# Moving the weight buffers of a two-block transformer kernel by 32 bytes: 192 in place of 224 bytes (modulo 256) from the split activations

## The chip, the cores and the metric

The kernel runs on one core of a Trainium2 chip. The metric is device time in microseconds for one execution; lower is better. Times without another word are medians of several executions, and a profiled execution has its own time.

## The reference

Two different two-layer blocks run one after the other on 256 tokens of width 1024, in fp32. The core of both, cut down:

```python
def first_block(...):
    for l in range(2):
        x = x + 0.5 * swiglu(rmsnorm(x, ffn1_norm[l]), w_ffn1_in[l], w_ffn1_out[l])   # 1024 -> 2*2816 -> 1024
        u = rmsnorm(x, mix_norm[l])
        c_q, c_kv, k_r, hq, hf, hi, hgate, mq, gates = split_sizes(u @ w_in[l], IN_SPLITS)
        merged = g0 * (mla(...) @ w_o_mla[l]) + g1 * (hgrn2(...) @ w_o_hg[l]) + g2 * (memory(...) @ w_o_mem[l])
        x = x + merged @ w_out[l]
        x = x + 0.5 * swiglu(rmsnorm(x, ffn2_norm[l]), w_ffn2_in[l], w_ffn2_out[l])
    return rmsnorm(x, final_norm)

def second_block(...):
    for i in range(2):
        h = h + 0.5 * swiglu_2(rms_norm(h, ...), ffn1_wi[i], ffn1_wo[i])
        ya, yb, yc = diff_attention(...), nsa_attention(...), swa_sink_attention(...)   # from n @ w_in[i]
        h = h + (s(ga) * (ya @ w_branch[i, 0]) + s(gb) * (yb @ w_branch[i, 1]) + s(gc) * (yc @ w_branch[i, 2])) @ w_out[i]
        h = h + 0.5 * swiglu_2(rms_norm(h, ...), ffn2_wi[i], ffn2_wo[i])
        h = h + s(rms_norm(h, ...) @ w_ple_gate[i]) * (p[i] @ w_ple[i])
    return rms_norm(h, final_norm)
```

There are eight feed-forwards of the shape 1024 to 5632 to 1024, and they hold most of the matmuls.

## The kernel before

Activations lie transposed: 128 partitions hold features, and the free dimension holds 8 tiles of 256 tokens (X, U). Weights stream through in slabs of at most 128 x 2048 words (8 KB per partition, 1 MB), each used once. A slab lands in a buffer RAW by a transfer of the sync queue.

Most products are made from split operands. A matrix a is cut into a high part (fp32r, a copy of a by ScalarE) and a low part (a less the high part, by VectorE), and a product is the sum of three fp32r matmuls: high x high, low x high and high x low. For the weights these parts are WH and WL; WL overwrites RAW at the same address. For the activations they are UH and UL (normed x), HH and HL (hidden layer of a feed-forward), MH and ML (merged branches), OTH and OTL, NAH and NAL, MEMH and MEML (outputs and memory of branches). One pass of fp32r works on a stationary tile of 128 x 128 and a moving one of 128 x 256. Some products, left unsplit, read RAW and U or REGION in fp32, and appear as two matmuls each.

Eight places hold slabs. Places 0 to 2 (BASE) are buffers of their own: RAW0/WL0, WH0, RAW1/WL1, and so on. Places 3 to 7 (OVERLAYS) lie inside one large buffer, REGION, at word offsets 11312, 15408, 19504, 0 and 4096, in stages where that part is free; HH, HL, MH, ML and the other split activations lie in REGION too. A planner (Plan.slab) gives each slab the place that came free first among those that its stage may use: feed-forwards use places 0 to 5 or 0 to 4, the input projections of the mixers 0 to 2 and 6, 7. The sync queue waits until the last product that reads a place is done and then issues the next load into it.

On TensorE the first matrix of a feed-forward is the loop at L1070: per slab and side, eight high weights against UH, eight low weights against UH, eight high weights against UL. It is opened by L1006, L1010 and L1014 (product_first's like is L994), which wait tile by tile for UH and UL; then L1041, L1043 and at times L1046 and L1051 sum squares for the norm in fp32. The second matrix is the loop at L1091: for each of 8 or 6 tiles WH x HH, WL x HH, WH x HL. All other products go through the helper whose matmul is L963; for split operands its order is WH x high, WH x low, WL x high. "Token" products have it the other way about, with the activations stationary and the weights moving. WH is made at L1520 on ScalarE, WL at L1908 on VectorE.

The helper apart(name, residue) sets where buffers begin: it adds an unused pad so that the next buffer begins at a given number of bytes, modulo 256, from the point line, which is where UL ends and, since X, U, UH and UL are 8192 bytes each, where UH and UL begin too, modulo 256:

```python
        line = nc.sbuf_base % LINE
        def apart(name, residue):
            gap = (line + residue - (nc.sbuf_base + 31) // 32 * 32) % LINE
            if gap:
                sb(name, [P, gap // 4])
        for i in BASE:
            apart(f"LOW_PAD{i}", LOW_AT[i])
            ...
            apart(f"HIGH_PAD{i}", HIGH_AT[i])
        ...
        apart("REGION_PAD", REGION_AT)
```

The order in SBUF is: constants (2135 words), vectors (778 words), X, U, UH, UL, LOW_PAD0, RAW0, WH0, RAW1, WH1, RAW2, WH2, small tensors, REGION_PAD, REGION, ROWS.

Of the kernel before, what the change touches and what calls it, by code (L numbers as in the profile page):

```python
# [66 lines left out]
PLACES = len(BASE) + len(OVERLAYS)  # L67
PARTS = (8, 8, 6)
LINE = 256
LOW_AT, HIGH_AT, REGION_AT = (224, 224, 224), (224, 224, 224), 32  # L70


C_Q, C_KV, C_KR, C_HQ, C_HF, C_HI, C_HG, C_MQ, C_GATE = 0, 384, 640, 672, 1184, 1696, 2208, 2720, 3232
# [2543 lines left out]
```

## Time and profile before

| | |
|---|---|
| median of 3 executions | 2764.62 us (2764.57 to 2770.87) |
| profiled execution | 2762.26 us, of which the span from first to last instruction is 2760.5 |
| TensorE matmul busy | 2703.6 us, 98% of the span, 21936 matmuls |
| VectorE busy | 1837.9 us, 67% |
| ScalarE busy | 1301.2 us, 47% |
| GpSimd busy | 71.8 us, 3% |
| DMA | 474.68 MB, mean 172 GB/s |

Matmuls are pipelined: one takes 280 ns from start to end, but the next starts 113 to 120 ns after it. So the mean duration of one tells nothing about the pace; the length of an undisturbed piece of work over its count does.

### The profile page before, as it was taken

The numbers are of one execution on the slowest core, as the hardware profiler recorded it, in microseconds if no ns is written. First come the engines' busy times: TensorE is split into PE (matmuls) and PEld (weight loads), VectorE is DVE, ScalarE is ACT, GpSimd is POOL, SyncE is SP. The second block draws the span as 40 slices with busy tenths as digits, with TensorE's granted clock in tenths as the row PEclk, the third lists the DMA queues.
The fourth block names the chain that finished last, engine by engine and source line by source line (L and its number), as shares of the span: only waits on it lengthen the run. The fifth ranks groups of instructions, "written<-read, shape, count | busy, mean of one in ns | idle before, by whom it ended". The sixth has DMA issues, their size and how long they took to land.

```text
span 2760.5 us, 51012 instructions
## 1 busy us (share of the span) xinstructions
PE 2703.6 (98%) x21936; PEld 2601.8 (94%) x21936; DVE 1837.9 (67%) x3012; ACT 1301.2 (47%) x1864; POOL 71.8 (3%) x66
## 2 busy tenths in 40 slices
PE   8999999999999999999999999999999999999998
PEld 8999899999999989999999998799999999889998
DVE  5677676666666866766666657766666664676665
ACT  5445544444444555444444335444464433454443
POOL 0000100000000010000000001100000000110000
PEclk9999999999999999999999999999999999999999
DMA  7554466556555455555565753455555556444553
GB/s 264 183 168 138 138 174 201 184 180 202 184 184 156 138 168 174 177 184 179 189 205 172 208 156 116 120 173 194 185 170 192 178 184 175 130 108 164 192 187 104
DMA packets 481376, 474.68 MB, mean 172 GB/s; under 512 B 47104, under 2 KB 464512, under 8 KB 481024
## 3 DMA queue, kind: packets, MB, share of 16 engines
q1 hardware_dynamic: 477568, 460.93, 52.6%
q0 software_dynamic: 3584, 10.49, 1.4%
q8 instruction: 174, 2.85, 0.4%
q14 instruction: 50, 0.41, 0.0%
HBM read 465.09 MB, written 6.29 MB: 171 GB/s over the span
## 4 chain that ended last, share of the span: by engine, by line
PE 89%; DVE 5%; ACT 3%; DMA 1%; issue 1%; SPq 0%; DVEq 0%; ACTq 0%
PE ps L1070 34%; PE ps L963 32%; PE ps L1091 16%; PE ps L1132 2%; DVE WL L1908 1%; PE ps L1213 1%; PE ps L1177 1%; ACT WH L1520 1%; PE ps L1006 1%; PE ps L1010 1%; PE ps L1014 1%; DMA RAW<-in_w_in 1%; PE ps L1027 0%; ACT REGION L1587 0%; PE ps L994 0%
## 5 line engine op out<-in xcount | busy, mean ns | idle before, releaser
L1908 DVE TENSOR_TENSOR WL<-RAW,WH 128x2048 fp32r<-128x2048 f32 (+2 forms) x390 | 871.7, 2241 | 435.9 <-ACT WH L1520 434.2
L1520 ACT ACTIVATE WH<-RAW 128x2048 fp32r<-128x2048 f32 (+2 forms) x398 | 737.2, 1865 | 156.6 <-DMA RAW<-in_w_in 82.0
L1091 PE MATMUL ps<-HL,WH 128*128 128x256 f32 x1408 | 391.4, 278 | 0.0
L1091 PE MATMUL ps<-HH,WL 128*128 128x256 f32 x1408 | 390.8, 278 | 0.0
L1091 PE MATMUL ps<-HH,WH 128*128 128x256 f32 x1408 | 390.8, 278 | 0.0
L963 PE MATMUL ps<-UH,WH 128*128 128x256 f32 x1328 | 380.1, 286 | 2.5 <-DVE WL L1908 2.5
L1070 PE MATMUL ps<-UH,WH 128*128 128x256 f32 x2688 | 371.0, 280 | 0.8 <-DVE WL L1908 0.8
L963 PE MATMUL ps<-UL,WH 128*128 128x256 f32 x1328 | 371.7, 280 | 0.0
L963 PE MATMUL ps<-UH,WL 128*128 128x256 f32 x1328 | 371.3, 280 | 0.0
L1070 PE MATMUL ps<-UH,WL 128*128 128x256 f32 x2688 | 368.7, 280 | 0.0
L1070 PE MATMUL ps<-UL,WH 128*128 128x256 f32 x2688 | 368.7, 280 | 0.0
L1070 PEld LDWEIGHTS ps<-UH,WH 128*128 128x128 f32 x2688 | 338.0, 188 | 1.9 <-DVE WL L1908 1.0
L1070 PEld LDWEIGHTS ps<-UL,WH 128*128 128x128 f32 x2688 | 337.5, 188 | 0.0
L1070 PEld LDWEIGHTS ps<-UH,WL 128*128 128x128 f32 x2688 | 337.4, 188 | 0.0
L1091 PEld LDWEIGHTS ps<-HH,WL 128*128 128x128 f32 x1408 | 264.8, 188 | 0.0
L1091 PEld LDWEIGHTS ps<-HL,WH 128*128 128x128 f32 x1408 | 264.5, 188 | 0.0
L1091 PEld LDWEIGHTS ps<-HH,WH 128*128 128x128 f32 x1408 | 264.2, 188 | 0.0
L963 PEld LDWEIGHTS ps<-UH,WH 128*128 128x128 f32 x1328 | 250.2, 188 | 11.3 <-issue 5.6
L963 PEld LDWEIGHTS ps<-UL,WH 128*128 128x128 f32 x1328 | 250.4, 189 | 0.7 <-issue 0.5
L963 PEld LDWEIGHTS ps<-UH,WL 128*128 128x128 f32 x1328 | 250.2, 188 | 0.0
L1537 ACT ACTIVATE HH<-U 128x256 fp32r<-128x256 f32 x176 | 66.4, 420 | 272.0 <-DVE U L1969 272.0
L1524 ACT ACTIVATE UH<-X,vec_sb 128x256 fp32r<-128x256 f32 x104 | 51.4, 507 | 252.0 <-DVE X L1898 252.0
(335 smaller groups left out, 3610.2 us busy)
## 6 DMA issues: line engine op xcount, KB each, us to landing
RAW<-in_w_ffn_in SPq DMA_DIRECT2D x88, 1024.0 KB, 5.0
RAW<-in_ffn_wi SPq DMA_DIRECT2D x88, 1024.0 KB, 4.9
RAW<-in_w_in SPq DMA_DIRECT2D x86, 1024.0 KB, 5.3
RAW<-in_w_ffn_out SPq DMA_DIRECT2D x32, 1024.0 KB, 5.0
RAW<-in_ffn_wo SPq DMA_DIRECT2D x32, 1024.0 KB, 5.1
RAW<-in_w_out SPq DMA_DIRECT2D x16, 1024.0 KB, 5.2
RAW<-in_w_ffn_out SPq DMA_DIRECT2D x16, 768.0 KB, 4.4
RAW<-in_ffn_wo SPq DMA_DIRECT2D x16, 768.0 KB, 4.3
```

What stands on the lines that cost most here:

```text
L963: last = nc.tensor.matmul(o, a, b, start=i == 0, stop=i == len(terms) - 1)
L1006: nc.tensor.matmul(bank(n + side, 0, T), wh[:, k, side * P:(side + 1) * P], UH[:, k, :], start=k == 0, stop=False)
L1010: nc.tensor.matmul(bank(n + side, 0, T), wl[:, k, side * P:(side + 1) * P], UH[:, k, :], start=False, stop=False)
L1014: last = nc.tensor.matmul(bank(n + side, 0, T), wh[:, k, side * P:(side + 1) * P], UL[:, k, :], start=False, stop=k == DK - 1)
L1070: last = nc.tensor.matmul(bank(n, 0, T), a[:, k, side * P:(side + 1) * P], b[:, k, :], start=i == 0 and k == 0, stop=i == 2 and k == DK - 1)
L1091: last = nc.tensor.matmul(bank(n + side, 0, T), a[:, k, side * P:(side + 1) * P], b[:, k0 + k, :], start=k0 + k == 0 and a is wh and b is ...
L1132: last = nc.tensor.matmul(bank(n, 0, T), slot(s, DK, 256)[:, k, m * P:(m + 1) * P], MRG[:, k, :], start=k == 0, stop=k == DK - 1)
L1177: last = nc.tensor.transpose(dst, src, ident)
L1520: nc.scalar.activation(split_ap(s, part_high(s)), raw_ap(s), ACT.Copy).then_inc(weights_high, 1)
L1524: nc.scalar.activation(UH[:, m, :], X[:, m, :], ACT.Copy, scale=gain[:, m:m + 1]).then_inc(u_high, 1)
L1537: nc.scalar.activation(HH[:, i, :], HF[:, i % 2, :], ACT.Copy).then_inc(hidden_high, 1)
L1908: v_.tensor_tensor(split_ap(s, part_low(s)), raw_ap(s), split_ap(s, part_high(s)).bitcast(FP), ALU.subtract)\
```

## The change

Three tuples of residues change, and nothing else. For the buffers of places 0 to 2 the target falls from 224 to 192, for REGION from 32 to 0.

```diff
 PARTS = (8, 8, 6)
 LINE = 256
-LOW_AT, HIGH_AT, REGION_AT = (224, 224, 224), (224, 224, 224), 32
+LOW_AT, HIGH_AT, REGION_AT = (192, 192, 192), (192, 192, 192), 0
```

## Rows read from the trace of the kernel before

**Rows 1.** The page: busy time, DMA queue, and the chain's shares by engine.

```profile
PE 2703.6 (98%) x21936; PEld 2601.8 (94%) x21936; DVE 1837.9 (67%) x3012; ACT 1301.2 (47%) x1864; POOL 71.8 (3%) x66
...
q1 hardware_dynamic: 477568, 460.93, 52.6%
...
PE 89%; DVE 5%; ACT 3%; DMA 1%; issue 1%; SPq 0%; DVEq 0%; ACTq 0%
```

**Rows 2.** Chain in order of time: start us, us, what and how many.

```profile
20.45 117.60 PE ps L1070 x1008
138.05 36.76 PE ps L1091 x312
...
620.16 59.84 PE ps L1091 x528
...
804.09 44.90 PE ps L1091 x396
...
1287.33 62.19 PE ps L1091 x528
1368.80 107.95 PE ps L1070 x912
1476.75 44.90 PE ps L1091 x396
...
2175.24 62.20 PE ps L1091 x528
```

**Rows 3.** The same, clipped to stretches of MEMH, place 6/7, MH, OTH, W7 moving.

```profile
411.21 8.40 PE ps L963 x70
...
221.19 11.48 PE ps L963 x97
...
1154.67 8.48 PE ps L963 x72
...
392.70 9.99 PE ps L963 x84
...
249.59 2.92 PE ps L963 x25
```

**Rows 4.** Groups by form: names, shapes, count, busy us, mean ns, idle before.

```profile
L963 PE MATMUL ps<-UH,WH 128*128 128x256 f32 x1328 | 380.1, 286 | 2.5 <-DVE WL L1908 2.5
...
L1070 PE MATMUL ps<-UH,WH 128*128 128x256 f32 x2688 | 371.0, 280 | 0.8 <-DVE WL L1908 0.8
...
L963 PE MATMUL ps<-REGION,RAW 128*128 128x256 f32 x552 | 121.5, 380 | 3.1 <-DVE REGION L2111 3.1
L963 PE MATMUL ps<-U,RAW 128*128 128x256 f32 x416 | 95.9, 384 | 0.0
...
L963 PE MATMUL ps<-WH,UH 128*128 128x256 f32 x160 | 45.7, 286 | 0.1
```

**Rows 5.** DMA issues, KB each, median us to landing: whole span, then 227 to 234.

```profile
RAW<-in_w_ffn_in SPq DMA_DIRECT2D x88, 1024.0 KB, 5.0
...
RAW<-in_w_in SPq DMA_DIRECT2D x86, 1024.0 KB, 5.3
...
RAW<-in_w_in SPq DMA_DIRECT2D x2, 1024.0 KB, 5.4
```

**Rows 6.** First feed-forward by stretches (PE, PEld, DVE, ACT, POOL, clock, DMA), and its slab work.

```profile
20.45:138.05 117.60, 117.60 (x1010) 117.60 (x1010) 77.04 (x105) 59.22 (x69) 0.00 (x0) 1.00 0.62 205
502.55:620.16 117.61, 117.61 (x1011) 117.61 (x1010) 76.40 (x104) 57.16 (x67) 0.00 (x0) 1.00 0.57 186
...
L1908 DVE TENSOR_TENSOR WL<-RAW,WH 128x2048 fp32r<-128x2048 f32 x22 | 50.4, 2293 | 41.0 <-ACT WH L1520 41.0
...
L1520 ACT ACTIVATE WH<-RAW 128x2048 fp32r<-128x2048 f32 x22 | 41.8, 1902 | 3.7 <-DMA RAW<-in_w_ffn_in 3.7
```

**Rows 7.** Chain in order of time: its longest pieces of DMA.

```profile
850.01 9.26 DMA RAW<-in_w_in
...
1522.08 6.80 DMA RAW<-in_w_in
```

**Rows 8.** Timeline of TensorE at three entries after fp32 work: start us, us, what.

```profile
382.20 0.28 PE L963 MATMUL ps<-UL,WH 128*128 128x256 f32 x1
...
382.78 0.28 PE L963 MATMUL ps<-UH,WH 128*128 128x256 f32 x1
...
386.39 0.28 PE L963 MATMUL ps<-UL,WH 128*128 128x256 f32 x1
...
386.98 0.28 PE L963 MATMUL ps<-UH,WH 128*128 128x256 f32 x1
...
484.74 0.28 PE L963 MATMUL ps<-ML,WH 128*128 128x256 f32 x1
484.86 0.28 PE L963 MATMUL ps<-MH,WL 128*128 128x256 f32 x1
484.98 0.28 PE L963 MATMUL ps<-MH,WH 128*128 128x256 f32 x1
485.09 0.28 PE L963 MATMUL ps<-ML,WH 128*128 128x256 f32 x1
485.21 0.28 PE L963 MATMUL ps<-MH,WL 128*128 128x256 f32 x1
485.33 0.28 PE L963 MATMUL ps<-MH,WH 128*128 128x256 f32 x1
```

## Prediction

> **What bounds the kernel now.** I read the page's shares first. TensorE is busy for 98% of the span, and 89% of the chain of waits is TensorE; VectorE is busy for 67%, ScalarE for 47%, the transfers take 52.6% of the 16 DMA engines [rows 1]. [...] The kernel's time is therefore the number of matmuls times the pace at which they follow each other, plus about a tenth of seams between stages. The next view is the chain in order of time, because it gives that pace: a piece names a start, a length and a count of matmuls. The reader should divide. In the first matrix of a feed-forward (L1070) seven of eight pieces are 117.6 us for 1008 matmuls, 116.7 ns each (the first stands for them); the eighth, at 1368.80, has 107.95 us for 912, 118.4 ns [rows 2]. In the second matrix (L1091) the same shape of matmul has two paces: 59.84 or 44.90 us for 528 or 396 is 113.3 ns (five of the eight feed-forwards), and 62.20 us for 528 and 36.76 for 312 is 117.8 ns (the other three) [rows 2]. Nothing lies between, and a pace once taken holds for the whole stage.
>
> **What the bytes say.** [...] The constants are 2135 words wide and the vectors 778; with what stands ahead of them, UH and UL begin at 32 (modulo 256). The weight buffers of places 0 to 5 begin at 0 before the change, HH, HL, MH, ML, OTH, and the weights of places 6 and 7 at 64, MEMH, MEML, NAH, NAL and OTL at 0. I define the distance as start of the stationary operand less start of the moving one. It is 224 for UH and UL against places 0 to 5, 192 for HH and HL, 32 for UH against places 6 and 7, 192 for MH and ML, 0 for MEMH and NAH. The paces sort by it: distance 0 takes 120.0 ns (8.40 us for 70), distance 32 takes 118.4 (11.48 for 97), 192 with MH takes 117.8 (8.48 for 72), OTH and OTL, a mixture of 192 and 0, take 118.9 (9.99 for 84), and with W of place 7 moving against a stationary UH, distance 224 again, 116.8 (2.92 for 25) [rows 3]. The cases show that pace and distance go together in this trace; that one makes the other is my reading.
>
> **What the change moves.** LOW_PAD0 becomes 32 bytes shorter, HIGH_PAD stays absent, and the region's target falls by the same 32, so that everything from RAW0 on slides down by 32 as one block, ROWS too. No instruction, wait or order changes. Two things inside the block keep their distance: HH and HL (192), MH, ML, OTH, OTL, MEMH, NAH. Only pairs with one operand outside the block (U, UH, UL, X, the constants) change. The diff's summary says that all weight buffers come to 192; that holds for places 0 to 5. For places 6 and 7, which start at the region's residue, the distance from UH goes from 32 to 0.
>
> **The terms, part by part.** The counts are those of the rows by form [rows 4]; of L963's 1328 times three matmuls on UH and UL 672 use places 6 and 7 (28 products of 24), and of the 160 times three with the weights moving 384 do, counted by the plan's places.
> (a) L1070, 3 x 2688 = 8064 matmuls, 224 to 192. The trace has two prices for 192: 113.3 ns and 117.8. That is -3.34 x 8064 = -26.9 us or +1.14 x 8064 = +9.2 us, all of it on the chain.
> (b) L963 on places 0 to 5, 3312 matmuls, and the openings (L1006, L1010, L1014, L994), 576: -13.0 us or +4.4 us by the same two prices.
> (c) Places 6 and 7: 672 x (120.0 - 118.4) = +1.1 us, and 384 with the distance going from 224 to 0, x 3.2 ns = +1.2 us. The 96 token matmuls of places 0 to 5 go to distance 64, which no row has: between 113.3 and 120.0 against 118.4, so -0.5 to +0.2 us, taken as nothing.
> (d) L1091 keeps its distance. It follows L1070 without a gap and holds its pace to the end, so I expect it to hold what L1070 has by then. If L1070 comes in at 117.8, the five second matrices now at 113.3 lose 62.20 - 59.84 = 2.36 us each, +11.8 us; if at 113.3, the three at 117.8 gain 7.1 us.
> (e) The fp32 matmuls on RAW have a mean of 380 ns with REGION moving (mostly distance 192) and 384 with U (224) [rows 4]; none of them gains more than 416 x 4 ns = 1.7 us, and the records of one include its waits. I take nothing.
> (f) Transfers. The weights' destination goes from 0 to 224 modulo 256. No row has a destination at 224. Loads of 1 MB land 5.0 to 5.3 us after issue [rows 5]; the two that go to places 6 and 7 at 227 and 233 us, at 64, land in 5.4 [rows 5]. The feed-forwards have cover: a slab is used for 5.6 us, the split work on it is 1.90 us of ScalarE and 2.29 of VectorE, and DMA is busy for 0.57 to 0.62 of the stage [rows 6]. On the chain DMA is 1%, with 9.26 and 6.80 us as its longest pieces at the seams [rows 7]. Ends: 0, and a fifth of 1% of 2760 us, +5.5 us. I take +1, since the loads at 64 are nearest.
> VectorE and ScalarE keep their work; the 2.5 us in which TensorE waits for WL [rows 4] would grow a little if it ran at 113.3, since each slab would be used up 0.16 us sooner (48 x 3.34 ns), against a cover of whole slabs.
>
> [...]
>
> **Which of the two paces.** Into 192 the trace has these entries. From a running L1070 the pace became 113.3 in five and 117.8 in three [rows 2]. After fp32 work, with a gap at the switch, MH came in at 117.8 from its first intervals (0.59 us for five) [rows 8], in all four layers; the OTH mixture [rows 3] never was near the 115.5 that two at 113.3 and one at 120 would give. After the change L1070 is entered as MH is, from the fp32 sums of the norm. One thing speaks for the other side. After such a switch UH doesn't always begin alike: from the second matmul on, five intervals take 0.58 us in one gate of an attention (382.20 to 382.78) and 0.59 in the next [rows 8]; five at 113.3 would be 0.57. The rows are rounded to 10 ns, so this is a hint, but an entry may fall either way.
>
> **The cases.**
> 1. Nearly all stretches at 117.8 (none to two of eight feed-forwards at 113.3): all at 117.8 is 9.2 + 4.4 + 2.3 + 11.8 + 1 = +28.7 us. Each feed-forward at 113.3 takes off 4.5 + 2.36 = 6.9. I take one: +22, that is 2762.3 + 22 = 2784 us. That is slower. The nearest rows, MH's, speak for it. Chance 0.46.
> 2. Nearly all at 113.3: -26.9 - 13.0 + 2.3 - 7.1 + 1 = -43.7, 2719 us; with two feed-forwards left at 117.8 it is 2732. For it: five of eight entries of L1091. This is the case on the other side. It decides from three feed-forwards at 113.3 on, where the sum crosses zero if a third of (b) is at 113.3 too. Chance 0.22.
> 3. A mixture, three to five at 113.3: with three +28.7 - 20.7 - 6.5 = +1.5, 2764; with five +28.7 - 34.5 - 10.9 = -16.7, 2746. Chance 0.24, a good half of it within 0.3%.
> 4. The distance does nothing, and the two paces of L1091 come from something else (its order of wh, wl, wh): 2762 to 2768 with the transfers. Against it: MH and MEMH have one and the same order of operands and differ by 2.2 ns. Chance 0.08.
>
> The profiled run took 2762.26 us around a span of 2760.5; the median is 2764.62, one run took 2770.87. One feed-forward that changes its pace is 2.4 to 6.9 us, so such a spread is what this reading expects. I make the sum against the profiled run.
>
> **Numbers.** Forecast 2784 us. The range goes from 2728 to 2796: below it only the end of case 2 with at most one at 117.8 is left out, above it case 1's end with the upper bound of (f). The likeliest case's own range is 2772 to 2796. About 0.3% (8 us) is what a measurement can tell from no change. Slower by more: case 1 and a little of 3, 0.49. Faster by more: case 2 and nearly half of 3, 0.31. Within: 0.20.
>
> **What would show it.** L1070's pieces on the chain: 118.7 us for 1008 at the one pace, 114.3 at the other; any other length breaks the two prices. L1091 behind each must have its pace; if it doesn't, (d) is wrong. L963 on places 6 and 7 must read 120.0. MH, MEMH and OTH must stand at 117.8, 120.0 and 118.9. Loads must still land in 5.0 to 5.6 us. If L1070 stays at 116.7, the cause is not the distance.

## The result and the profile after

The changed kernel takes 2775.45 us (median of 17 executions, 2764.87 to 2783.10), the kernel before 2764.05 (17 executions beside them, 2760.14 to 2770.87). The ratio is 1.0043, with a 95% interval of 1.0034 to 1.0052: 0.4% slower. (The ratios and intervals here are estimated over the executions of both kernels; they are not the quotient of the two medians.) The profiled execution took 2775.34 us, with a span of 2773.6 against 2760.5. Its mean granted clock was 0.997 against 0.996, so the clock doesn't explain a loss.

The page first: busy time, the hardware DMA queue, and the chain's shares by engine.

```profile
PE 2711.2 (98%) x21936; PEld 2608.6 (94%) x21936; DVE 1837.1 (66%) x3012; ACT 1301.0 (47%) x1864; POOL 72.8 (3%) x66
...
q1 hardware_dynamic: 477568, 460.93, 53.6%
...
PE 87%; DVE 6%; ACT 3%; DMA 2%; issue 1%; SPq 0%; DVEq 0%; ACTq 0%
```

Against [rows 1], the same 21936 matmuls; the transfers take 53.6% where they took 52.6, and on the chain DMA has 2% in place of 1, VectorE 6 in place of 5. The chain in order of time (start us, us, what and how many) answers to [rows 2]:

```profile
20.86 118.72 PE ps L1070 x1008
139.59 62.20 PE ps L1091 x528
505.65 118.72 PE ps L1070 x1008
624.37 62.19 PE ps L1091 x528
693.08 114.24 PE ps L1070 x1008
807.32 44.89 PE ps L1091 x396
1175.51 114.24 PE ps L1070 x1008
1289.76 57.81 PE ps L1091 x510
1368.81 108.06 PE ps L1070 x912
1476.88 62.20 PE ps L1091 x528
```

118.72 us for 1008 is 117.8 ns a matmul, 114.24 is 113.3. Nothing is at 116.7 any more. Two of the eight L1070 stretches run at 113.3, five at 117.8, and the one at 1368.81 is again interrupted. Each L1091 has the level of the L1070 ahead of it: 57.81 for 510 and 44.89 for 396 are 113.3, 62.20 for 528 is 117.8. Before, five of the eight L1091 stretches had 113.3; now two have.

One more clip of the same view, places 6 and 7 from 223 us on, whose distance from UH went from 32 to 0 (118.4 ns in [rows 3]):

```profile
223.15 11.40 PE ps L963 x95
```

That is 120.0 ns, as MEMH had it at distance 0 in [rows 3].

To see where the 13.1 us of the profiled spans went, I add up three parts of each trace: the eight L1070 stretches and the eight L1091 stretches, each from the start of its first matmul to the start of its last, and the rest. The eight steps from the last matmul of L1070 to the first of L1091, 0.9 us together in each trace, are in none of the three.

```
                              L1070    L1091    the rest    span
before                        943.8    484.9    1330.9      2760.5
after                         942.8    491.9    1338.0      2773.6
distance 192, landing at 0    951.7    496.5    1330.9      2780.1
distance 224, landing at 224  943.7    484.9    1336.3      2765.8
```

The first two lines are the result: -1.0 us in L1070, +7.0 in L1091, +7.1 in the rest. The last two are the first and the ninth experiment, which split the rest.

### The profile page after: what moved, and what is told of

It reads as the page before. It is cut to its first block, busy times and chain, and to the rows that moved or that the text cites. A ratio compares the mean times of both kernels' runs of the same rounds, so it can differ in the third digit from the quotient of the medians.

```text
span 2773.6 us, 51012 instructions
## 1 busy us (share of the span) xinstructions
PE 2711.2 (98%) x21936; PEld 2608.6 (94%) x21936; DVE 1837.1 (66%) x3012; ACT 1301.0 (47%) x1864; POOL 72.8 (3%) x66
## 3 DMA queue, kind: packets, MB, share of 16 engines
q1 hardware_dynamic: 477568, 460.93, 53.6%
## 4 chain that ended last, share of the span: by engine, by line
PE 87%; DVE 6%; ACT 3%; DMA 2%; issue 1%; SPq 0%; DVEq 0%; ACTq 0%
PE ps L1070 34%; PE ps L963 29%; PE ps L1091 17%; PE ps L1132 2%; DVE WL L1908 2%; DMA RAW<-in_w_in 1%; PE ps L1213 1%; ACT WH L1520 1%; PE ps L1177 1%; PE ps L1010 1%; PE ps L1014 1%; PE ps L1006 1%; ACT REGION L1587 0%; DMA RAW<-in_w_branch 0%; PE ps L994 0%
## 5 line engine op out<-in xcount | busy, mean ns | idle before, releaser
L1091 PE MATMUL ps<-HH,WH 128*128 128x256 f32 x1408 | 392.8, 279 | 0.0
L1091 PE MATMUL ps<-HH,WL 128*128 128x256 f32 x1408 | 391.8, 278 | 0.0
L1091 PE MATMUL ps<-HL,WH 128*128 128x256 f32 x1408 | 391.8, 278 | 0.0
L963 PE MATMUL ps<-UH,WH 128*128 128x256 f32 x1328 | 379.5, 286 | 4.8 <-DVE WL L1908 4.7
L963 PE MATMUL ps<-UH,WL 128*128 128x256 f32 x1328 | 371.1, 279 | 0.0
L1070 PE MATMUL ps<-UH,WH 128*128 128x256 f32 x2688 | 369.9, 279 | 1.1 <-DVE WL L1908 1.1
L963 PE MATMUL ps<-UL,WH 128*128 128x256 f32 x1328 | 371.0, 279 | 0.0
L1070 PE MATMUL ps<-UH,WL 128*128 128x256 f32 x2688 | 368.0, 278 | 0.0
L1070 PE MATMUL ps<-UL,WH 128*128 128x256 f32 x2688 | 367.5, 278 | 0.0
L1070 PEld LDWEIGHTS ps<-UH,WH 128*128 128x128 f32 x2688 | 337.7, 188 | 2.0 <-DVE WL L1908 1.3
L1070 PEld LDWEIGHTS ps<-UH,WL 128*128 128x128 f32 x2688 | 337.2, 188 | 0.0
L1070 PEld LDWEIGHTS ps<-UL,WH 128*128 128x128 f32 x2688 | 337.2, 188 | 0.0
L1091 PEld LDWEIGHTS ps<-HL,WH 128*128 128x128 f32 x1408 | 264.6, 188 | 0.0
L1091 PEld LDWEIGHTS ps<-HH,WH 128*128 128x128 f32 x1408 | 264.3, 188 | 0.0
L1091 PEld LDWEIGHTS ps<-HH,WL 128*128 128x128 f32 x1408 | 263.6, 187 | 0.0
L963 PEld LDWEIGHTS ps<-UH,WH 128*128 128x128 f32 x1328 | 249.9, 188 | 14.0 <-DVE WL L1908 8.0
L963 PEld LDWEIGHTS ps<-UL,WH 128*128 128x128 f32 x1328 | 250.0, 188 | 0.7 <-issue 0.5
L963 PEld LDWEIGHTS ps<-UH,WL 128*128 128x128 f32 x1328 | 250.0, 188 | 0.0
```

The costliest lines, as they stand in the source:

```text
L963: last = nc.tensor.matmul(o, a, b, start=i == 0, stop=i == len(terms) - 1)
L1070: last = nc.tensor.matmul(bank(n, 0, T), a[:, k, side * P:(side + 1) * P], b[:, k, :], start=i == 0 and k == 0, stop=i == 2 and k == DK - 1)
L1091: last = nc.tensor.matmul(bank(n + side, 0, T), a[:, k, side * P:(side + 1) * P], b[:, k0 + k, :], start=k0 + k == 0 and a is wh and b is ...
```

## The experiments

All kernels compute the whole reference. A median of the kernel before, from the same chip, stands beside each ("against"). Of every kernel one execution was traced. The comments in the diffs are mine, and lines that repeat an earlier diff are left out.

**One: the same distance with another landing place.** The whole block from X on moves up by 32 bytes, so that the weights keep 192 from UH and land at 0 modulo 256.

```diff
+        sb("FRONT_PAD", [P, 8])
         X = sb("X", [P, DK, T])
         U = sb("U", [P, DK, T])
```

> A pad of 32 bytes ahead of X moves everything from X on up by 32 bytes: the distance of the weights from UH is 192 as in the changed kernel, but the weights begin at 0 modulo 256 again, as before the change. Theory (distance sets the pace): paces of the changed kernel, only 113.3 and 117.8 ns in L1070 and L1091, 120.0 on places 6 and 7; time within 2764 to 2785. Rival (the destination of the transfers): as before the change, L1070 at 116.7 ns and 2764 us. Loads of 1 MB for the feed-forwards should land in 5.0 us against 5.1 after the change if the destination matters at all.

It took 2767.68 us (2750.25 to 2784.09, 10 executions) against 2764.80, ratio 1.0005 (0.9982 to 1.0028). The added line shifts line numbers by one: L1071 here is L1070, L1092 is L1091. Chain in order of time, then DMA issues (KB each, us to landing), then the queue's share:

```profile
503.53 118.72 PE ps L1071 x1008
622.25 62.19 PE ps L1092 x528
690.95 118.72 PE ps L1071 x1008
...
RAW<-in_w_ffn_in SPq DMA_DIRECT2D x88, 1024.0 KB, 5.0
...
RAW<-in_w_in SPq DMA_DIRECT2D x86, 1024.0 KB, 5.3
...
q1 hardware_dynamic: 477568, 460.93, 52.1%
```

The levels are those of distance 192 alone, though every start address of the weights is that of the kernel before: 116.7 is gone from the feed-forwards. So the absolute address of the weights doesn't set the pace. Nor does that of UH: it begins at 32 (modulo 256) in the kernels before and after, which differ in pace, and at 32 and 64 in the changed kernel and this one, which have the same levels. In this execution none of the eight feed-forwards had 113.3. With the 6.9 us that one is worth (4.5 in L1070, 2.4 in L1091), 2750.25 to 2784.09 is as wide as zero to five of them; I infer that the same program draws them anew at each execution, as only one was traced. And the rest is 1330.9 us again, as before the change, with landings of 5.0 and 5.3 us, where the changed kernel had 5.1 and 5.6.

**Two to four: other distances.** Each sets three numbers so that the block slides and HH stays at 192. The diff is against the kernel before.

```diff
-LOW_AT, HIGH_AT, REGION_AT = (224, 224, 224), (224, 224, 224), 32
+LOW_AT, HIGH_AT, REGION_AT = (160, 160, 160), (160, 160, 160), 224   # two
+LOW_AT, HIGH_AT, REGION_AT = (128, 128, 128), (128, 128, 128), 192   # three
+LOW_AT, HIGH_AT, REGION_AT = (64, 64, 64), (64, 64, 64), 128         # four
```

> Weights 160 bytes (modulo 256) from the split activations, REGION moved along so that HH stays at 192. No row has this distance. Theory: L1070 takes a pace of its own, between 113.3 and 120.0 ns, the same in all eight feed-forwards or one of two levels, and L1091 keeps its two levels. If the penalty falls steadily from 120.0 at 0 over 116.7 at 224, 160 gives 113.3 throughout: 26.9 us less in L1070, about 2725 us. Rival (distance is not the cause): 2764 us and 116.7.

> Weights 128 bytes from the split activations, the farthest there is modulo 256; places 6 and 7 at 192. Theory: 113.3 ns throughout L1070, 2720 to 2730 us, if nearness is what costs; between 2725 and 2785 otherwise. Rival (distance is not the cause): 2764 us.

> Weights 64 bytes from the split activations; places 6 and 7 at 128. In the changed kernel the few token products at 64 go at 113.3 ns. Theory: L1070 at 113.3 throughout, 2720 to 2730 us. Rival (two levels at every distance but 0, the entry decides): some feed-forwards at 117.8, 2740 to 2785 us.

Measured against 2764.80 us: at 160 2807.15 us, ratio 1.0150 (1.0135 to 1.0165); at 128 2797.87, 1.0119 (1.0104 to 1.0135); at 64 2772.20 (2757.27 to 2776.38), 1.0021 (1.0006 to 1.0037). The chains of 160, of 128 and of 64, in this order:

```profile
508.59 120.95 PE ps L1070 x1008
629.54 62.18 PE ps L1091 x528
```

```profile
626.20 62.19 PE ps L1091 x528
694.94 120.96 PE ps L1070 x1008
...
1184.98 119.62 PE ps L1070 x1008
```

```profile
503.81 118.72 PE ps L1070 x1008
...
691.23 114.27 PE ps L1070 x1008
805.50 46.65 PE ps L1091 x396
```

160 gives 120.0 ns in every feed-forward; 128 gives 118.7 in five and 120.0 in two; 64 gives the two levels of 192. My guess that the cost falls with nearness modulo 256, and that the far end would be free, was wrong: 128 and 160 are nearly as dear as 0. What survives is the theory that distance sets the pace, and of the fourth run's rival that 64 has two levels and a stretch takes one of them at its entry. Its "two levels at every distance but 0" is too wide: 160 shows 120.0 alone. The last fence also shows a thing that I had not expected: L1070 at 113.3 at distance 64 was followed by L1091 at 192 with 117.8 (46.65 us for 396). The level was lost at the change from UH to HH, where the distance goes from 64 to 192 and the start of the activations moves by 128 bytes.

**Five: the hidden layer alone.** HH and HL move by 32 bytes within REGION of the kernel before.

```diff
-        HH, HL = overlay("HH", [P, FK, T], 0), overlay("HL", [P, FK, T], FK * T)
+        HH, HL = overlay("HH", [P, FK, T], 8), overlay("HL", [P, FK, T], FK * T + 8)
```

> The kernel before, with HH and HL alone 32 bytes farther up in REGION: their distance from the weights is 160 in place of 192, everything else stays. Theory (each pair of operands has the pace of its own distance): L1070 stays at 116.7 ns, L1091 goes at 119.9 to 120.1 as L1070 did at 160, 63.2 us for 528 in all eight feed-forwards; 485 us become 506, about 2785 us. Rival (only the block as a whole, or its place in memory, matters, or L1091 takes what it enters with): L1091 keeps its two levels, 2764 us.

2783.43 us against 2766.12, ratio 1.0065 (1.0049 to 1.0081), and the chain:

```profile
503.57 117.60 PE ps L1070 x1008
621.17 63.35 PE ps L1091 x528
...
690.99 117.61 PE ps L1070 x1008
```

L1091 goes at 120.0 in all eight, L1070 doesn't notice. The eight L1091 stretches add up to 505.9 us, where 506 was expected. This is the cleanest case: two tensors moved, and only the matmuls that read them changed.

**Six: places 6 and 7 too.** The first experiment with these two places 192 bytes up, so that all weights are at 192.

```diff
-OVERLAYS = {3: 11312, 4: 15408, 5: 19504, 6: 0, 7: 4096}
+OVERLAYS = {3: 11312, 4: 15408, 5: 19504, 6: 48, 7: 4144}
```

> As the first experiment (distance 192, destination 0), and places 6 and 7 moved 192 bytes up in REGION, so that they too are at 192 from UH, as the change's summary says. Theory: their 672 and 384 matmuls go at 113.3 or 117.8 in place of 120.0: 2.3 to 7 us less than the first experiment, 2761 to 2765 us at the same share of fast stretches. Rival (places 6 and 7 are hidden behind the split work): no difference, 2768. The count of feed-forwards at 113.3 changes from execution to execution and blurs this by 7 us each.

2765.76 us (2753.69 to 2777.19) against 2766.12, ratio 1.0003 (0.9981 to 1.0025). The 2 us to the first experiment are less than the noise of the levels, so this run is inconclusive on time. Its trace is not. Programs and order of matmuls are the same, so equal matmuls can be added up in each trace, where no wait lengthens their steps: 925 of the 1056 matmuls on places 6 and 7 take 108.9 us before the change, 110.9 after it, 111.0 in the first experiment and 106.9 here, 4 us less than there.

**Seven and eight: two distances at once.** Places 0 to 2 and places 3 to 5 get different distances.

```diff
+LOW_AT, HIGH_AT, REGION_AT = (224, 224, 224), (224, 224, 224), 0     # seven: 224 and 192
+LOW_AT, HIGH_AT, REGION_AT = (192, 192, 192), (192, 192, 192), 128   # eight: 192 and 64
```

> Places 0 to 2 at 224 from UH, places 3 to 5 at 192, and the same two distances from HH. Theory: each slab has the pace of its own place, 116.7 at 224 and 113.3 or 117.8 at 192, drawn anew at each change of slab. If running at 224 leads into 113.3 as it did in five of eight entries of L1091, slabs at 192 are mostly at 113.3 and the time is about 2750 to 2755 us; if it is drawn evenly, 2765. Rival (a stretch keeps one pace whatever follows): whole feed-forwards at one pace.

> Places 0 to 2 at 192 from UH, places 3 to 5 at 64; from HH 64 and 192. Both have the same two levels. Theory: if the level is carried across (113.3 at one is the state that gives 113.3 at the other), whole feed-forwards keep a level and the time is 2765 to 2785; if each change of slab draws anew, the level changes from slab to slab. The fourth experiment speaks for a third way: there 113.3 at 64 in L1070 became 117.8 at 192 in L1091, so that 117.8 takes over for good, 2785 to 2795 us.

Seven took 2767.92 us (2758.94 to 2773.30) against 2766.12, ratio 1.0006 (0.9992 to 1.0021). Its chain:

```profile
502.95 116.00 PE ps L1070 x1008
618.95 60.64 PE ps L1091 x528
685.89 118.62 PE ps L1070 x1008
804.51 62.19 PE ps L1091 x528
```

116.00 us is the mean of slabs at 116.7 and 113.3; 118.62 is 117.8 in nearly every slab, at 224 as well as at 192. So nothing is drawn at a change between these two distances: a stretch has one of two levels, of which the upper is 117.8 at both distances and the lower is 116.7 or 113.3. That is the rival's "a stretch keeps one", in levels and not in paces.

Eight took 2749.15 us (2748.16 to 2750.18) against 2766.12, ratio 0.9942 (0.9926 to 0.9957), though all three of my expectations were of 2765 us or more. The chain, and below it the L1091 stretch from 616 us on in two clips:

```profile
501.92 114.45 PE ps L1070 x1008
616.38 60.86 PE ps L1091 x528
...
616.50 30.59 PE ps L1091 x261
...
647.43 28.67 PE ps L1091 x253
```

The first clip has 117.2 ns on average, the second 113.3. Slab by slab the trace shows L1091 beginning at 117.8 in all eight feed-forwards and going over to 113.3 at one of the changes of place, never back; L1070 is at 113.3 by the fourth slab after its opening at the latest, but for the one interrupted stretch. With the planner's places beside the slabs, one sees which change does it. One feed-forward, slabs in order (place, its distance, ns a matmul; the slab of the opening is left out):

```
L1070 from 501.9 us   1 (192) 117.8   3 (64) 113.3   2 (192) 113.3   5 (64) 113.3
L1091 from 616.4 us   5 (192) 117.8   4 (192) 117.8   0 (64) 117.8   1 (64) 117.8   3 (192) 117.8   2 (64) 113.3
```

It is a change from distance 192 to 64 each time. In L1070 that is a change from places 0 to 2 to places 3 to 5; in L1091 it is the other way about, so particular places are not the cause. In the traces of the eighth, tenth and eleventh experiments 15 uninterrupted L1070 stretches begin at 117.8, and all 15 leave it at the first such change; the eight L1091 stretches here leave it at the first (two) or the second (six). No change from 64 to 192 did it, and 113.3 outlives both.

**Nine: the landing place alone.** The kernel before with 224 bytes ahead of X: no distance between activations and weights changes, the weights land at 224.

```diff
+        sb("FRONT_PAD", [P, 56]); X = sb("X", [P, DK, T])
```

> The kernel before with a pad of 224 bytes ahead of X: all distances as before (224 and 192), but the weights land at 224 modulo 256 as in the changed kernel, in place of 0. Theory (the destination costs at the seams): paces as before the change, L1070 at 116.7 ns; what lies between the feed-forward stretches grows by some 7 us, as between the first experiment (1330.9 us) and the changed kernel (1338.0), 2768 to 2774 us; loads of 1 MB land in 5.1 us for 5.0. Rival (the 7 us come from the distances after all): 2765 us.

2769.12 us (2767.36 to 2775.62) against 2764.46, ratio 1.0024 (1.0014 to 1.0034). Chain, DMA issues and queue share:

```profile
502.80 117.61 PE ps L1070 x1008
620.40 59.84 PE ps L1091 x528
...
RAW<-in_w_ffn_in SPq DMA_DIRECT2D x88, 1024.0 KB, 5.1
...
RAW<-in_w_in SPq DMA_DIRECT2D x86, 1024.0 KB, 5.6
...
q1 hardware_dynamic: 477568, 460.93, 53.5%
```

Paces as before the change, five L1091 stretches at 113.3 and three at 117.8 as before it (though not the same ones), and the rest is 1336.3 us in place of 1330.9: the landing place costs 5.4 us, all of it outside the two stretches. That is one trace against one; the medians differ by 4.7 us.

**Ten and eleven: a kernel that uses it.** Ten takes the eighth and moves HH by 128 bytes, so that each place has one distance from UH and HH. Eleven adds the pad of 32 bytes (landing at 0 and 128) and puts places 6 and 7 at 192.

```diff
+LOW_AT, HIGH_AT, REGION_AT = (192, 192, 192), (192, 192, 192), 128
+        HH, HL = overlay("HH", [P, FK, T], 32), overlay("HL", [P, FK, T], FK * T + 32)
+        sb("FRONT_PAD", [P, 8]); X = sb("X", [P, DK, T])               # eleven
+OVERLAYS = {3: 11312, 4: 15408, 5: 19504, 6: 16, 7: 4112}              # eleven
```

> As the eighth experiment (places 0 to 2 at 192, places 3 to 5 at 64 from UH), with HH and HL 128 bytes farther up in REGION, so that each place has the same distance from HH as from UH. Theory: the level is carried from L1070 into L1091 when the distance stays, and 113.3 is carried over a change between 192 and 64; so all eight L1091 stretches start and end at 113.3, 59.7 us each in place of 60.2 to 61.3, 486 us become 478, about 2741 us. Rival (L1091 always starts at 117.8 after a change of operands and is kicked out later): 2749 us.

> As the tenth experiment, with a pad of 32 bytes ahead of X, so that places 0 to 2 land at 0 modulo 256 and 3 to 5 at 128, and with places 6 and 7 moved 64 bytes up, to 192 from UH and destination 0. Theory: the seams lose most of the 7 us that the destination costs, and 1056 matmuls go at 113.3 or 117.8 in place of 118.6: 5 to 9 us below the tenth, 2732 to 2737 us. Rival (destination without effect): as the tenth.

Ten: 2739.56 us against 2764.46, ratio 0.9916 (0.9902 to 0.9929). Eleven: 2732.44 (2731.86 to 2733.14), ratio 0.9892 (0.9877 to 0.9907). Both within 2 us of what was expected. The chain of eleven:

```profile
499.74 114.47 PE ps L1070 x1008
614.21 59.84 PE ps L1091 x528
680.35 114.26 PE ps L1070 x1008
794.61 44.89 PE ps L1091 x396
```

All eight L1091 stretches are at 113.3 from the first slab (477.8 us together, where 478 was expected). So the level is carried here. That the distance stays is not enough for it: in the eighth trace five of the eight feed-forwards go from a last slab at 192 and 113.3 ns in L1070 to a first slab at 192 in L1091, and begin there at 117.8. What ten and eleven have, and eight has not, is that HH begins where UH does, modulo 256. From ten to eleven the rest falls from 1337.0 to 1330.3 us; landing place and places 6 and 7 changed together, and were not told apart. Eleven beats the kernel before by 1.1% and the changed one by more, with pads only.

## Why the prediction was right, and where it was not

It forecast 2784 us, slower; 2775 us was measured, slower, and inside the range. The prices of the two levels were read right. That five of the seven uninterrupted stretches came in at 117.8, and with it the direction, was a bet with a chance of 0.46; the runs have not shown why an entry falls one way.

- **Pace is matmul count times a level that hangs on the distance.** Right. L1070 was to have 118.7 or 114.3 us for 1008 matmuls and nothing else; it has 118.72 and 114.24. Experiments one, five and nine settle what was only a reading before: at one distance moving both operands leaves the levels (one, nine), and moving the hidden layer alone by 32 bytes takes its own 4224 matmuls from 113.3 or 117.8 ns to 120.0 and leaves the seven undisturbed stretches of L1070 at 116.7 (five). The distances are reckoned modulo 256, and the trace before bears that out for one step of 256 bytes: in the program as built UH begins at byte 44576, the parts of places 0 to 2 at odd multiples of 256 bytes (WL0 at 61184) and those of places 3 to 5 at even ones (WL3 at 166400), and the seven undisturbed L1070 stretches, which run through slabs of both kinds, have 116.6 to 116.8 ns in every 48 matmuls behind the first 48.
- **(a) and the count of stretches.** The two prices were right, the count was off by one: I took one feed-forward at 113.3, the profiled execution had two. By the prediction's own sum two give 28.7 - 13.8 = +14.9 us, and the spans differ by 13.1. A part of (a) was not there to be lost: the interrupted stretch stood at 118.4 ns before and kept it (107.95 and 108.06 us), where the sum has it lose as the others. The count is no property of the kernel; the 17 executions reach from 2764.87 to 2783.10, which by this price is one to some four stretches.
- **(d) L1091 holds what L1070 has.** Right for this change in all eight, and it is where about half of the loss is: L1091 lost 7.0 us without having been touched, as three of its stretches went from 113.3 to 117.8 (3 x 2.36 = 7.1). But the step was put too generally. Where HH begins at the same byte as UH, modulo 256, the level was carried in 48 of 48 entries (after, one, six, seven, ten, eleven). Where HH begins 128 bytes from UH, an L1070 at 113.3 was followed by an L1091 at 117.8 in 9 of 9 (one in the fourth run, eight in the eighth). Before the change HH begins at 64 and UH at 32; the change puts both at 32. That brought the case in which (d) holds, and the prediction didn't name it.
- **(b) L963.** This term was mis-sized: +4.4 us, with all of it at 117.8 where all had been at 116.7. Of 138 undisturbed products on UH and places 0 to 5, 24 are at 113.3 in the changed kernel, and 23 were at 117.8 in the kernel before already. Added up matmul by matmul these products grow by 0.4 us and the openings shrink by 0.2. So distance 224 has a second level too, 117.8, that the prediction didn't see.
- **(c) Places 6 and 7.** Right: 120.0 was said and measured, and the 925 undisturbed matmuls of its 1056 grow from 108.9 to 110.9 us, 2.0 where 2.3 was said for all.
- **(f) The landing place.** This term was mis-sized: +1 us taken, with 5.5 as the upper end; the ninth run shows 5.4. That the upper end fits is luck: the fifth of the 1% that DMA had on the chain was my estimate, and no run shows transfers a fifth longer. In the ninth the queue is busy for 53.5% of 2765.8 us against 52.6% of 2760.5, 2% longer. I had chosen the lower value by the rows of places 6 and 7 at 64, which are the wrong neighbour: landings of 1 MB go from 5.0 to 5.1 us in the feed-forwards, but from 5.3 to 5.6 for the input projections. Which waits the 5.4 us lie in was not followed up. The errors of (b) and (f) nearly cancelled.

The rest of the changed kernel thus comes to 1330.9 + 5.4 for landing, and 1.7 us for (b) and (c) together; the sums matmul by matmul give 1.9 for the two. In the first experiment the same sums give 0.0, as more products drew 113.3 there, which is why its rest is that of the kernel before.

What stays open: why the same distance has two levels, what in an entry selects one, and why MH, at 192 in every kernel but mixtures, was at 117.8 in every undisturbed stretch there. The traces narrow the second question. Into L1091 at 192 from an L1070 at 224 the level was 113.3 in 10 of 16 entries (before, nine); from 160, 128 or 64 it was 117.8 in all 24 (two, three, four). Distance and start of HH changed together in these, so neither is shown to be the cause. The runs show the levels and what carries or ends them, not the mechanism underneath.

## What to carry to other kernels

When a kernel's time is a count of matmuls times their spacing, divide pieces of the chain by their counts in every stretch; if equal matmuls have several spacings, tabulate them against the start addresses of the stationary and moving operand modulo 256 before anything else is tuned. A change of layout moves three things at once: the pace of the pairs whose distance changed, the pace of stretches that merely follow them, and the landing place of the transfers; test each with a pad of its own. And when one program spreads over 34 us while a near relative repeats within 4, look for stretches that settle at one level or another.

## What the runs showed of the hardware

- Spacing of fp32r matmuls (128x128 on 128x256) by distance, stationary less moving, modulo 256: 0: 120.0 ns; 32: 118.4; 64: 113.3 or 117.8; 128: 118.7 or 120.0; 160: 120.0; 192: 113.3 or 117.8; 224: 116.7 or 117.8. Fp32 matmuls with RAW stationary against U or REGION (L963, L1132) follow each other at 216 ns in every trace: of the 1159 steps between 200 and 240 ns 1147 or 1148 are of 214 to 217, the others of 218 to 222.
- An uninterrupted stretch takes its level at the entry and, where its places have one distance, keeps it over its 1008 or 528 matmuls and over changes of weights and slab, and over the change from L1070 to L1091 when HH begins at the same byte as UH, modulo 256 (48 of 48). 113.3 is lost there when they are 128 bytes apart (9 of 9). Within a stretch a change from 192 to 64 ends 117.8 at the first or second time (23 of 23), and 113.3 is kept over changes either way.
- Kernels in whose trace nothing in L1070 and L1091 is at 113.3, and L1070 has no such level, repeat within 1.0 to 4.4 us (two, three, five; 4 executions each); the first experiment, in which every feed-forward may take either level, spreads over 34 us (10 executions); eight, ten and eleven, where all end at 113.3, spread over 1.3 to 2.2 us (4 each).
- Weights landing at 224 modulo 256 in place of 0 cost 5.4 us here by the traces (4.7 by the medians); 401536 of the queue's 477568 packets are of 1 KB.
